# The order of the opening DMA issues in a one-core decoder step

### What is the reference?

```python
def rmsnorm(x, g):
    return x * lax.rsqrt(jnp.mean(x * x, axis=-1, keepdims=True) + RMS_EPS) * g

proj = rmsnorm(x, ln_mix[0]) @ w_in             # 1024 -> 2 * 1024
gate, xb = gelu(proj[..., :1024]), proj[..., 1024:]
xc = conv_b + sum(xcat[:, k:k + t] * conv_w[k] for k in range(4))
r = sigmoid(xh @ gate_a_w + gate_a_b)           # 8 heads of 128 x 128
i = sigmoid(xh @ gate_x_w + gate_x_b)
...                                             # scan, output projection, experts
```

### What does the change do?

SyncE asks for tile 0 behind the first piece of X and ahead of the other three, and no longer behind all four. ScalarE issues wg, ident, sel and iota in decay(), which square() calls after the eight squares, and no longer before them. No transfer is added or dropped, and no wait is changed.

```diff
         def _(sp):
-            for k in range(X_LOADS):
-                part = slice(k * DC // X_LOADS, (k + 1) * DC // X_LOADS)
-                sp.dma_start(X[:, part, :], a["x"][:, part, :]).then_inc(x_in[k], 16)
-
             def load(t, s):
                 src = a["stream"][t] if isinstance(t, int) else \
                     a["stream"][bass.ds(t, 1)].rearrange("a p f -> (a p) f")
                 sp.dma_start(raw[s][:], src).then_inc(raw_full[s], 16)
+
+            for k in range(X_LOADS):
+                part = slice(k * DC // X_LOADS, (k + 1) * DC // X_LOADS)
+                sp.dma_start(X[:, part, :], a["x"][:, part, :]).then_inc(x_in[k], 16)
+                if k == 0:
+                    load(FIRST["w_x"], 0)
...
                 for s in range(SLOTS):
                     if before:
                         sp.wait_ge(*last_use(before, COUNT[before] - SLOTS + s))
-                    load(t0 + s, s)
+                    if before or s:
+                        load(t0 + s, s)
...
                 act.dma_start(t[:], a[name]).then_inc(lam_in, 16)
-            act.dma_start(wg[:], a["wg"]).then_inc(lru_in, 16)
-            for t, name in ((ident, "ident"), (sel, "sel"), (iota, "iota")):
-                act.dma_start(t[:], a[name]).then_inc(const_in, 16)
-
             def decay():
 
+                act.dma_start(wg[:], a["wg"]).then_inc(lru_in, 16)
+                for t, name in ((ident, "ident"), (sel, "sel"), (iota, "iota")):
+                    act.dma_start(t[:], a[name]).then_inc(const_in, 16)
                 act.wait_ge(lam_in, 16 * 3)
                 link(act.activation(SP[:, 0, :], lru[:, C_LAM:C_LAM + DC], ACT.Abs))
```

### What did one profiled run look like?

How to read it: one execution, slowest core, us unless ns; L and a number is a source line. 1 busy time by engine, 2 the same in 40 slices (tenths; PEclk the granted TensorE clock), 3 DMA queues, 4 the chain that set the end, 5 groups by cost and what they waited for, 6 DMA issues and landing times.

```text
span 2028.7 us, 38831 instructions
## 1 busy us (share of the span) xinstructions
PE 1981.5 (98%) x11872; PEld 1721.5 (85%) x11872; DVE 1465.9 (72%) x3413; ACT 995.5 (49%) x2066; POOL 893.4 (44%) x743
## 2 busy tenths in 40 slices
PE   7999999999999999998998999999999999999998
PEld 5799999999998888887665599999999998888886
DVE  5545995888878877886205245995888878877887
ACT  2445557444455555554114245557444455555554
POOL 1056998766662212220000056998777662211220
PEclk9999999999999999999989999999999999999999
DMA  4354555444459988886826054555444458888884
GB/s 165 128 177 145 180 184 183 148 144 139 142 190 315 312 289 272 297 290 211 305 86 208 30 171 143 186 181 181 147 143 145 145 183 304 308 302 268 293 295 149
DMA packets 118468, 410.00 MB, mean 202 GB/s; under 512 B 14786, under 2 KB 15970, under 8 KB 117634
## 3 DMA queue, kind: packets, MB, share of 16 engines
q1 hardware_dynamic: 95664, 333.75, 47.1%
q0 software_dynamic: 18432, 67.12, 11.2%
q10 hardware_dynamic: 4306, 8.34, 1.2%
HBM read 407.37 MB, written 1.66 MB: 202 GB/s over the span
## 4 chain that ended last, share of the span: by engine, by line
PE 60%; issue 24%; POOL 15%; POOLq 0%; ACT 0%; DVE 0%; ACTq 0%; DVEq 0%
PE ps L578 32%; POOL lo L1812 14%; PE ps L539 12%; PE ps L541 6%; PE ps L552 6%; PE ps L466 1%; PE ps L467 1%; PE ps L468 1%; POOLq L1811 0%; POOL SQ L1788 0%; ACT rows L1061 0%; POOLq L1816 0%; DVE XT L1518 0%; PE ps L609 0%; ACT hi L916 0%
## 5 line engine op out<-in xcount | busy, mean ns | idle before, releaser
L1812 POOL TENSOR_TENSOR lo<-raw,hi 128x512 fp32r<-128x512 f32 x576 | 741.2, 1290 | 461.3 <-ACT hi L916 422.5
L916 ACT ACTIVATE hi<-raw 128x512 fp32r<-128x512 f32 x1088 | 654.5, 624 | 438.9 <-PE ps L541 243.6
L578 PE MATMUL ps<-hi,WH 128*128 128x512 f32 x1024 | 398.7, 389 | 0.0
L578 PE MATMUL ps<-lo,WH 128*128 128x512 f32 x1024 | 398.4, 389 | 0.0
L578 PE MATMUL ps<-hi,WL 128*128 128x512 f32 x1024 | 398.4, 389 | 0.0
L539 PE MATMUL ps<-XHL,hi 128*128 128x512 f32 x1056 | 383.3, 402 | 0.0
L1474 DVE TENSOR_TENSOR lo<-raw,hi 128x512 fp32r<-128x512 f32 x512 | 332.1, 688 | 0.7 <-ACT hi L916 0.7
L541 PE MATMUL ps<-XHL,lo 128*128 128x256 f32 x1056 | 295.9, 280 | 0.0
L467 PE MATMUL ps<-XHL,hi 128*128 128x256 f32 x992 | 281.5, 284 | 0.0
L468 PE MATMUL ps<-XHL,lo 128*128 128x256 f32 x992 | 279.7, 282 | 0.0
L466 PE MATMUL ps<-XHL,hi 128*128 128x256 f32 x992 | 278.1, 280 | 0.7 <-POOL lo L1812 0.7
(11 more groups left out here) (297 smaller groups left out, 2800.0 us busy)
## 6 DMA issues: line engine op xcount, KB each, us to landing
raw<-in_stream SPq DMA_DIRECT2D x592, 512.0 KB, 3.3
pg<-in_pool SPq DMA_DIRECT2D x64, 320.0 KB, 5.2
SK<-in_sk ACTq DMA_DIRECT2D x2, 1024.0 KB, 8.2
X<-in_x SPq DMA_DIRECT2D x4, 288.0 KB, 4.2
wg<-in_wg ACTq DMA_DIRECT2D x1, 1024.0 KB, 8.4
rows<-in_u_rows,SE POOLq DMA_INDIRECT x64, 5.4
rows<-in_v_rows,SE POOLq DMA_INDIRECT x64, 5.4
wukn<-in_wukn ACTq DMA_DIRECT2D x1, 1024.0 KB, 5.6
```

The source lines that it names most:

```text
L578: mm = pe.matmul(ps[4 + 2 * half + nb][:], w[s % 2][:, t], x[k % 4][:], start=first and n == 0, stop=last and n == 2, skip_group_check=True)
L916: act.activation(hi[k % 4][:], raw[s][:, half * HALF:(half + 1) * HALF], ACT.Copy)\
L1812: pool.tensor_tensor(lo[k % 4][:], raw[k // 2][:, half], hi[k % 4][:].bitcast(F32), ALU.subtract)\
```

### How long did it take before?

| | before |
|---|---|
| median of 3 runs | 2028.94 us (2028.82 to 2029.34) |
| the profiled execution | 2030.47 us, its span 2028.7 us |
| PE busy | 1981.5 us (98%) |
| PEld, DVE, ACT, POOL busy | 1721.5, 1465.9, 995.5, 893.4 us |
| PE busy in the first 50.7 us slice | 7 tenths |
| HBM traffic | 202 GB/s over the span |

### What was predicted before the run?

TensorE was taken to bound the kernel, idle until its first weight tile; the matmul on the squares moving from 18.2 to 12.4 us takes about 5.8 us off 2028.9, giving 2023.2 us, range 2021.7 to 2025.0.

### Did it help?

The edit hardly moved the run time (-0.31%).

The changed kernel took 2019.18 us in the median of 18 runs (2018.29 to 2026.62). The kernel before, run beside it, took 2027.66 us (18 runs, 2026.06 to 2029.38). The ratio is 0.9969, with a 95% interval of 0.9962 to 0.9976: about 6.3 us less, 4.9 to 7.7. The three runs around 2028.94 us in the table ahead of the prediction are among before's 18.

A forecast was written before the change was run, and what follows sets the result against it.

The forecast's parts named there:

- DMA traffic holds the first tile: Opening: full DMA engines (404 GB/s) move X (1,152 KB), tile 0 (512 KB) and most of wg (1,024 KB) before tile 0 is complete.
- The first tile: Opening: tile 0 was estimated to land at about 5.5 us, where TensorE had idled until 12.40 us.
- X's last piece: Opening: the last piece of X, which let VectorE go on at 10.90 us, was estimated at 8 to 9 us.
- Tile 0's matmuls: Opening, TensorE: 5.94 us as before plus a little waiting for X's pieces, ending near 12.2 us instead of 18.2.
- The sum of squares: Opening: GpSimd's seven adds (6.15 us) run from about 5 us, end near 12 us; the matmul on them at about 12.4.
- The late issues: ScalarE's four issues between squares and root delay the root perhaps 2 us, within slack; gates' weights have some 8 us.
- The way to the other side: Late issues and two table loads hold the root, wg comes late, TensorE waits at first gates: 2031 us; slower, chance 0.02.
- 5.8 us off 2028.9: Final sum: the matmul on the squares moves from 18.2 to 12.4 us, and about 5.8 us comes off the total.
- TensorE is busy without a gap once its first tile is there: After the opening: TensorE busy 25.00 of 25.00 us in a later stretch, so the shift reaches the end nearly whole.

### Why was the prediction right about the opening and wrong about the time?

The main cause of the measured gain is that TensorE's first tile starts at 5.53 us in place of 12.40, so that the matmul on the sum of squares comes at 12.42 us in place of 18.18. That shift reached the end whole: from the reading of that sum to the end of layer 0 both kernels took 930.47 us, and from the end of the attention to the output 866.43 us. Measured over all runs the gain is 6.3 us (4.9 to 7.7, ratio 0.9969), and the opening's 5.7 us lie within that interval.

- That DMA traffic holds the first tile, and that wg's 1,024 KB are most of what can be taken out of the way: right. With tile 0's place alone changed, the last piece of X held VectorE until 11.62 us beside wg, and 4.1 us were gained in the opening; with wg moved alone 2.1 us; with both 5.7. The Trainium skill, page "DMA: Bandwidth & Descriptors", section "Issuing engines are not separate DMA queues", says that transfers of all issuing engines run on the same 16 DMA engines and interleave. The trace agrees: X came from SyncE and wg from ScalarE, and with wg alone moved the last piece of X landed at 7.95 us in place of 10.88, and the first tile at 9.18 in place of 12.40.
- The first tile was put at 5.5 us and landed at 5.53. X's last piece was put at 8 to 9 us and landed at 8.2; it was no longer what held the work, as the last wait for X, of 0.33 us, ended at 7.50.
- Tile 0's matmuls, taken as 5.94 us and nearly 0.8 us of waiting for X, took 6.92 without such a wait. Twelve of them took 511 to 846 ns, where in the kernel before eight took 481 to 849 and all others 406; they came twice as far apart as the later ones, as at TensorE's lower level of 1.2 GHz. The profile's clock figure reads 1.00 there, so the level is inferred from the spacing. Four more such matmuls at some 0.24 us each make 0.96 of the 0.98 us that tile 0 took longer. That they ended at 12.45, close to the 12.2 forecast (before they ended at 18.34, taken as 18.2), is partly luck: what was set aside for waits went into slow matmuls.
- The sum of squares, called nearly as tight, was: it ended at 12.28 us.
- The late issues, feared to hold the root or the gates' weights, cost nothing: ScalarE stood ready for the root 0.30 us before its input came, and TensorE ran from 12.98 us on without a wait at the gates. The way to the other side, 2031 us, didn't occur.

The step that failed is the last one: "5.8 us off 2028.9", with the claim that TensorE is busy without a gap once its first tile is there, so that nothing but the shift changes. That claim was read from 25 us of layer 0. The shift does reach the end, but one part behind it has no length of its own, and the sum put its effect at nothing. The attention, where TensorE idled eleven times for 0.7 to 5.7 us in the trace of before, took 199.65 to 209.00 us in eight profiled executions, with a mean granted clock of 0.97 down to 0.92 of full speed. So the kernel before, whose three runs at 2028.8 to 2029.3 us looked exact, ran from 2023.44 to 2030.18 us in later ones, and the changed kernel at 2018.3 to 2019.9 us in eleven runs of 18 and at 2022.7 to 2026.6 us in seven. The forecast 2023.2 us lies in the upper heap, its range from 2021.7 to 2025.0 holds four of the 18 runs and nothing of the lower heap, and the median fell into the lower one, 2019.18 us. The miss of 4.0 us adds up so: the 2028.9 us of three runs were 1.3 above the median of before's 18, the opening was right to 0.1, and of the 8.5 us between the medians 2.8 are not the opening. As all other stretches kept their lengths in eight traces, these are how the executions fell in the attention: in the one pair of traces it was 1.67 us. Had the median fallen into the upper heap, the forecast would have been met by luck.

That this rest is no work saved is seen by moving the changed kernel nearly as a whole. With the norm's sum read 1.8 us later, it ran from 2020.55 to 2027.63 us, and with it 5.2 us later from 2024.15 to 2031.04, the times of the kernel before, though both halves of the change were in it. Six kernels can be compared: the one before, the changed one, each half of the change alone, and the changed one moved by either amount. Their fastest runs, less the time at which the norm's sum was read, are 2004.6 to 2005.8 us; their means, less the same, are 2006.6 to 2009.8 us, with 2007.9 for the changed kernel and 2008.1 to 2008.9 for the one before. That the granted clock makes the scatter is argued and not shown. In the traces of these six the attention is longer where more time was spent at 1.2 GHz (200.83 us with 20.5 us of it, 207.09 to 208.10 with 34.1), and half of that time covers all but 1.4 us of their differences, an estimate. In the changed kernel's 18 runs the two heaps differ in clock without exception; among the kernel before's runs single ones don't keep that order (2026.14 us at 0.994, 2025.47 at 0.992). Ten filling matmuls in the widest gap (5.59 us) did raise the clock behind it and made the next 64 matmuls 2.04 us faster, but 1.88 us of it went into a wait for the next weight tile, and the scatter stayed.

The Trainium skill, page "TensorE: Matmul & The Clock Gate", section "What's actually happening", says: "the default state is throttled, and activity releases the throttle", and calls the window of the activity monitor free-running, one that does not reset when a kernel starts, so that the same kernel meets it at another point in each run. The measurements agree: TensorE's first matmuls came half as fast as the later ones in every trace, a wait of 1.87 us was followed by 1.2 GHz in the execution of the kernel before and by 2.4 GHz in that of the changed one, and no delay made the runs crowd at one time.

Not settled: whether the change alters the odds of a short attention. At a clock of 0.994 the changed kernel had 11 of 18 runs, the kernel before 13 of 54 in the later comparisons, a difference that chance alone would give in about one case of 125; but the changed kernel moved by 1.8 us had 4 of 10 and by 5.2 us 2 of 10, which 11 of 18 doesn't clearly exceed (one case of 10), and the runs were made at different times. So the place of the work in the execution may matter for the odds, and these runs don't decide it.

### What carries over to other kernels?

In an opening where the DMA engines are full, order the transfers by who waits first and move what is needed late out of both queues: each half of this change gave less (4.1 and 2.1 us) than the two together (5.7). Where a kernel has a stretch with many short idle gaps of TensorE, a close group of three times says little on its scatter: read the granted clock of that stretch, and give a range that is as wide as it can be long or short. A median over two heaps exaggerates: here it moved by 8.5 us where the means moved by 6.7 and the work by 5.7. To measure a gain of some microseconds there, subtract the starts of the same instruction at both ends of each stretch; here that gave every part but one to 0.04 us.

### What did the runs show of the hardware?

- The same idle gap may or may not be followed by a lower granted clock: 1.87 us was in one execution (0.50 from 982.1 to 985.4 us) and was not in another (1.00 from 976.3 to 979.7 us).
- The executions differ by up to 9.35 us in the 200 us of the attention and by 0.04 us in the 1,797 us of the two stretches around it.
- TensorE's first matmuls were slow in every trace, and how many differed: eight of some 687 ns when they started at 12.40 us, twelve from 5.53 and twelve from 9.18, then 406 ns. So the first tile took 5.94, 6.92 and 7.08 us.
- SyncE's issue of 16 cache pages took 12.95 us, and the four weight tiles behind them landed 8.7 to 11.6 us after their own issue, where the kernel's weight tiles mostly take 3.4 us.
